# The delta rule's levels in two head halves, and the prompt attention as a pipeline of eight stages over nine turns

**Profile.** The page is one execution under the profiler, slowest core; times in us unless marked ns, Lnnn a source line. Parts: engine busy times, 40 slices in busy tenths (PEclk is TensorE's granted clock), DMA queues, the critical chain, the costliest instruction groups (busy, mean ns, idle before and its releaser), DMA issues.

```text
span 1473.1 us, 24357 instructions
## 1 busy us (share of the span) xinstructions
PE 1379.8 (94%) x8677; PEld 1246.2 (85%) x8677; DVE 913.1 (62%) x1493; ACT 665.3 (45%) x1251; POOL 360.2 (24%) x240
## 2 busy tenths in 40 slices
PE   5999999999997999999987878779999999999999
PEld 4999999988786998787876766468999999998787
DVE  4977777644446776647557766644787777754444
ACT  5555555533334553533354332442555555543333
POOL 1555555400000000212121321000455555520000
PEclk9999999999998999999999999889999999999999
DMA  5232222270101422111022025580122222235000
GB/s 172 87 90 87 85 86 87 90 287 0 29 0 34 142 67 90 34 53 49 10 76 84 1 77 190 197 293 2 58 79 86 84 86 86 86 116 205 19 17 36
DMA packets 139255, 127.27 MB, mean 86 GB/s; under 512 B 3782, under 2 KB 107846, under 8 KB 139197
## 3 DMA queue, kind: packets, MB, share of 16 engines
q1 hardware_dynamic: 136684, 117.15, 24.8%
q0 software_dynamic: 2512, 9.34, 1.8%
HBM read 115.83 MB, written 10.39 MB: 86 GB/s over the span
## 4 chain that ended last, share of the span: by engine, by line
PE 85%; DVE 9%; ACT 2%; issue 2%; DMA 1%; POOL 0%; SPq 0%; DVEq 0%; ACTq 0%
PE psum_all L943 23%; PE psum_all L944 23%; PE psum_all L945 22%; PE psum_all L953 6%; PE psum_all L1807 2%; PE psum_all L1820 1%; PE psum_all L513 1%; DMA K_c<-cache_k 1%; ACT pr L2138 1%; PE psum_all L1923 1%; DMA x_tok<-x_prompt 1%; PE psum_all L1812 1%; DVE x_norm L463 0%; PE psum_all L2184 0%; DVE pc L2114 0%
## 5 line engine op out<-in xcount | busy, mean ns | idle before, releaser
L943 PE MATMUL psum_all<-hw_hi,gu_op 128*128 128x320 f32 x1200 | 373.4, 311 | 3.9 <-DVE gu_op L580 3.9
L944 PE MATMUL psum_all<-hw_lo,gu_op 128*128 128x320 f32 x1200 | 371.7, 310 | 0.0
L945 PE MATMUL psum_all<-hw_hi,gu_op 128*128 128x320 f32 x1200 | 369.1, 308 | 0.0
L943 PEld LDWEIGHTS psum_all<-hw_hi,gu_op 128*128 128x128 f32 x1200 | 226.8, 189 | 4.8 <-DVE gu_op L580 4.3
L945 PEld LDWEIGHTS psum_all<-hw_hi,gu_op 128*128 128x128 f32 x1200 | 226.7, 189 | 0.0
L944 PEld LDWEIGHTS psum_all<-hw_lo,gu_op 128*128 128x128 f32 x1200 | 226.4, 189 | 0.0
L828 POOL TENSOR_TENSOR w_sum<-raw_gu 128x512 f32<-128x512 f32 x80 | 141.2, 1765 | 224.9 <-DVE gu_op L595 219.1
L595 DVE TENSOR_TENSOR gu_op<-w_sum,gu_op 128x512 fp32r<-128x512 f32 x160 | 160.6, 1005 | 56.5 <-ACT gu_op L591 51.4
L943 PE MATMUL psum_all<-wd_hi,a_hi 128*128 128x512 f32 x440 | 171.4, 390 | 1.7 <-DVE x_tok L961 1.7
L616 DVE TENSOR_TENSOR a_lo<-aT,a_hi 128x640 fp32r<-128x640 f32 x88 | 72.6, 825 | 160.4 <-ACT a_hi L608 160.4
L945 PE MATMUL psum_all<-wd_hi,a_lo 128*128 128x512 f32 x440 | 171.2, 389 | 0.0
(11 more groups left out here) (363 smaller groups left out, 2476.5 us busy)
## 6 DMA issues: line engine op xcount, KB each, us to landing
raw_gu<-ffn_w_gu SPq DMA_DIRECT2D x80, 512.0 KB, 4.6
wd<-ffn_w_down SPq DMA_DIRECT2D x2, 4096.0 KB, 21.1
raw_b<-w_in SPq DMA_DIRECT2D x8, 1024.0 KB, 5.3
K_c<-cache_k SPq DMA_DIRECT2D x8, 1024.0 KB, 8.7
V_c<-cache_v SPq DMA_DIRECT2D x8, 1024.0 KB, 5.5
wd<-ffn_w_down SPq DMA_DIRECT2D x2, 3584.0 KB, 12.3
raw_cv<-w_in SPq DMA_DIRECT2D x13, 512.0 KB, 4.0
wd<-ffn_w_down SPq DMA_DIRECT2D x6, 1024.0 KB, 5.1
```

What stands on the lines that cost most here:

```text
L943: nc.tensor.matmul(out, lhs_hi, rhs_hi, start=start, stop=False, skip_group_check=True)
L944: nc.tensor.matmul(out, lhs_hi, rhs_lo, start=False, stop=False, skip_group_check=True)
L945: return nc.tensor.matmul(out, lhs_lo, rhs_hi, start=False, stop=stop, skip_group_check=True)
```

**Starting point.**

| what | value |
|---|---|
| median of 3 runs | 1472.61 us |
| the profiled execution | 1474.93 us |
| its span in the trace | 1473.1 us |
| PE busy | 1379.8 us, 94% |
| DVE busy | 913.1 us, 62% |
| ACT busy | 665.3 us, 45% |
| POOL busy | 360.2 us, 24% |
| mean granted TensorE clock | 0.979 |

**Computes.**

```python
# group A, per block of frames and head: solve a unit lower triangular system
A = jnp.where(strict, bc[..., None] * kk * dec, 0.0) + jnp.eye(chunk, dtype=jnp.float32)
sol = lax.linalg.triangular_solve(A, rhs, left_side=True, lower=True, unit_diagonal=True)
u0, w = sol[..., :DV], sol[..., DV:]
def step(S, inp):
    u0_i, w_i, qk_i, qd_i, kd_i, gl_i = inp
    u = u0_i - jnp.einsum('bhck,bhkv->bhcv', w_i, S)
    o = jnp.einsum('bhck,bhkv->bhcv', qd_i, S) + jnp.einsum('bhcs,bhsv->bhcv', qk_i, u)
    S = S * gl_i[..., None, None] + jnp.einsum('bhck,bhcv->bhkv', kd_i, u)
    return S, o

# group B, prompt: query tiles of 128 rows, keys up to the end of the row's 64-frame chunk
def diff_attention(q, k, v, mask, lam):
    s = jnp.einsum('bqhmd,bshmd->bhmqs', q, k, preferred_element_type=jnp.float32) * (DIFF_DK ** -0.5)
    if mask is not None:
        s = jnp.where(mask, s, -jnp.inf)
    p = jax.nn.softmax(s, axis=-1)
    p = p[:, :, 0] - lam * p[:, :, 1]
    return jnp.einsum('bhqs,bshv->bqhv', p.astype(v.dtype), v)
```

**Patch.** The levels go in two halves of two heads, `a` = 0 and 1, with a PSUM bank for each half. The second half runs one turn behind the first. Where the kernel before transposed into bank 6 and let DVE copy `Rm`, and copied `Xm` on ACT, the corner's product and the transpose of `Tm` now stand in one bank and one ACT copy of 512 columns moves both to `XR`, per half; DVE keeps the subtraction, 256 columns a half. A tile takes one turn more (22, the last 14).

The prompt attention is cut into eight stages spread over nine turns. A new unit starts every two turns for the first twelve units, every three turns for the last four, and its scores alternate between banks 0/1 and 2/3. The scale of the first map's probabilities is moved to the copy of the output (`inv_sum`), so that one DVE pass over the probabilities is left instead of two. The prompt attention takes 44 turns.

```diff
--- before.py
+++ after.py
...
+        inv_sum = late.put("inv_sum", [P, 4, MAPS])
-        Rm, nwT, u_sb, S_p = (g2.put(n, H4) for n in "Rm nwT u_sb S_p".split())
+        XR = g2.put("XR", [P, 2, 2, 2, P])
+        Xm, Rm = XR[:, :, 0], XR[:, :, 1]
+        Xh, Rh = (lambda h, w=w: XR[:, h // 2, w, h % 2, :] for w in range(2))
+        nwT, u_sb, S_p = (g2.put(n, H4) for n in "nwT u_sb S_p".split())
         tx_at = g2.at
-        Tm, Xm = g2.put("Tm", H4), g2.put("Xm", H4)
+        Tm = g2.put("Tm", H4)
...
-        UPB = [sum(2 * (v - 1) - 1 for v in LV[:t]) for t in range(TT + 1)]
         XB = [sum(v - 1 for v in LV[:t]) for t in range(TT + 1)]
+        nth_half = lambda t, l, a: 2 * (XB[t] + l - 1) + a + 1
+        HALF_BANK = (5, 6)
+        in_halves = lambda ap: ap.rearrange("p (a b) d -> p a b d", b=2)
...
             n = LV[t] - 1
+
+            def update(l, a):
+                dve.wait_ge(N["level_mm"], nth_half(t, l, a))
+                out = XR[:, a, 1] if l == n else Tm[:, 2 * a:2 * a + 2, :]
+                V.tensor_tensor(out, out, b4(HALF_BANK[a])[:, 0:2], ALU.subtract)\
+                    .then_inc(N["level_upd"], 1)
+
             for l in range(1, n + 1):
-                u = UPB[t] + 2 * (l - 1)
                 if l > 1:
-                    dve.wait_ge(N["t0"], XB[t] + l)
-                    V.tensor_copy(Rm[:], b4(6)).then_inc(N["level_upd"], 1)
-                yield
-                dve.wait_ge(N["level_mm"], XB[t] + l)
-                if l == 1:
-                    dve.wait_ge(N["t0c"], t + 1)
-                else:
-                    dve.wait_ge(N["level_upd"], u)
-                if l < n:
-                    V.tensor_tensor(Tm[:], Tm[:], b4(5), ALU.subtract).then_inc(N["level_upd"], 1)
-                else:
-                    V.tensor_tensor(Rm[:], Rm[:], b4(6), ALU.subtract).then_inc(N["level_upd"], 1)
-                yield
+                    update(l - 1, 1)
+                yield
+                update(l, 0)
+                yield
+            update(n, 1)
+            yield
             yield
...
-            act.wait_ge(N["t0"], XB[t] + 1)
-            nc.scalar.activation(Tm[:], b4(6), ACT.Copy).then_inc(N["t0c"], 1)
+            act.wait_ge(N["t0"], t + 1)
+            nc.scalar.activation(Tm[:], b4(7), ACT.Copy).then_inc(N["t0c"], 1)
             yield
             for l in range(1, LV[t]):
-                act.wait_ge(N["x_mm"], XB[t] + l)
-                nc.scalar.activation(Xm[:], b4(7), ACT.Copy).then_inc(N["x_copied"], 1)
-                yield
-                yield
+                for a in range(2):
+                    act.wait_ge(N["x_mm"], nth_half(t, l, a))
+                    src = b4(HALF_BANK[a])
+                    if l == 1:
+                        copy = nc.scalar.activation(XR[:, a, 0], src[:, 0:2], ACT.Copy)
+                    else:
+                        copy = nc.scalar.activation(XR[:, a], in_halves(src), ACT.Copy)
+                    copy.then_inc(N["x_copied"], 1)
+                    yield
+            yield
             act.wait_ge(N["w_mm"], t + 1)
...
-                    pool.wait_ge(N["x_mm"], XB[t] + i - 2)
...
+            pe.wait_ge(N["masked"], 2 * t + 1)
             for h in range(HEADS):
-                last = nc.tensor.transpose(psum[6][:, hc(h)], Rm[:, h, :], ident)
+                last = nc.tensor.transpose(psum[7][:, hc(h)], Rh(h), ident)
             last.then_inc(N["t0"], 1)
...
             n = LV[t] - 1
-            for l in range(1, n + 1):
-                pe.wait_ge(N["ct"], CTB[t] + l + 1)
+
+            def corner(l, a):
+
+                if a == 0:
+                    pe.wait_ge(N["ct"], CTB[t] + l + 1)
                 if l == 1:
                     pe.wait_ge(N["t0c"], t + 1)
+                    pe.wait_ge(N["masked"], 2 * t + 2)
                 else:
-                    pe.wait_ge(N["level_upd"], UPB[t] + 2 * (l - 1) - 1)
-                for h in range(HEADS):
-                    last = nc.tensor.matmul(psum[7][:, hc(h)], CT[l % 2][:, h, :], Tm[:, h, :],
-                                            start=True, stop=True)
+                    pe.wait_ge(N["level_upd"], nth_half(t, l - 1, a))
+                out = psum[HALF_BANK[a]]
+                for i in range(2):
+                    last = nc.tensor.matmul(out[:, hc(i)], CT[l % 2][:, 2 * a + i, :],
+                                            Tm[:, 2 * a + i, :], start=True, stop=True)
+                if l > 1:
+                    for i in range(2):
+                        last = nc.tensor.transpose(out[:, hc(2 + i)], Tm[:, 2 * a + i, :], ident)
                 last.then_inc(N["x_mm"], 1)
+
+            def correction(l, a):
+
+                pe.wait_ge(N["x_copied"], nth_half(t, l, a))
+                for i in range(2):
+                    x, r = Xh(2 * a + i), Rh(2 * a + i)
+                    last = nc.tensor.matmul(psum[HALF_BANK[a]][:, hc(i)], r if l < n else x,
+                                            x if l < n else r, start=True, stop=True)
+                last.then_inc(N["level_mm"], 1)
+
+            for l in range(1, n + 1):
+                corner(l, 0)
                 if l > 1:
-                    for h in range(HEADS):
-                        last = nc.tensor.transpose(psum[6][:, hc(h)], Tm[:, h, :], ident)
-                    last.then_inc(N["t0"], 1)
-                yield
-                pe.wait_ge(N["x_copied"], XB[t] + l)
-                if l > 1:
-                    pe.wait_ge(N["level_upd"], UPB[t] + 2 * (l - 1))
-                for h in range(HEADS):
-                    if l < n:
-                        last = nc.tensor.matmul(psum[5][:, hc(h)], Rm[:, h, :], Xm[:, h, :],
-                                                start=True, stop=True)
-                    else:
-                        last = nc.tensor.matmul(psum[6][:, hc(h)], Xm[:, h, :], Rm[:, h, :],
-                                                start=True, stop=True)
-                last.then_inc(N["level_mm"], 1)
-                yield
-            pe.wait_ge(N["level_upd"], UPB[t + 1])
+                    correction(l - 1, 1)
+                yield
+                correction(l, 0)
+                corner(l, 1)
+                yield
+            correction(n, 1)
+            yield
+            pe.wait_ge(N["level_upd"], nth_half(t, n, 1))
...
@@ -2047,18 +2072,39 @@
 
         UNITS = [(qt, h) for qt in range(4) for h in range(HEADS)]
 
+        START = [2 * u if u < 12 else 26 + 3 * (u - 12) for u in range(len(UNITS))]
+        AT_TURN = {at: u for u, at in enumerate(START)}
+        (SCORES, MAXIMUM, PROBS, COMBINE, TURN, TURNED, VALUES, OUT) = (0, 1, 2, 3, 5, 6, 7, 8)
+
+        def att_turns(stages):
+
+            for turn in range(START[-1] + OUT + 1):
+                for stage, do in stages:
+                    if turn - stage in AT_TURN:
+                        do(AT_TURN[turn - stage])
+                yield
+
+        def values_out(u):
+
+            if UNITS[u][0] < 3:
+                return psum[4][:, 3 * P:4 * P]
+            return psum[2 * ((u + 1) % 2)][:, 0:P]
+
         def att_pe(pe):
             def scores(u):
                 qt, h = UNITS[u]
                 n = P * (qt + 1)
-                if u:
-                    pe.wait_ge(N["probs"], 2 * u)
+                if u >= 2:
+                    pe.wait_ge(N["probs"], 2 * (u - 1))
+                if u >= 15:
+                    pe.wait_ge(N["pv_copied"], u - 2)
                 for m in range(MAPS):
                     rows = slice(DK * m, DK * m + DK)
-                    nc.tensor.matmul(psum[m][:, 0:n], qT[rows, h, qt * P:(qt + 1) * P],
+                    bank = psum[2 * (u % 2) + m]
+                    nc.tensor.matmul(bank[:, 0:n], qT[rows, h, qt * P:(qt + 1) * P],
                                      kTn[rows, h, 0:n], start=True, stop=False,
                                      skip_group_check=True)
-                    last = nc.tensor.matmul(psum[m][:, n - 64:n], late_neg[rows, :],
+                    last = nc.tensor.matmul(bank[:, n - 64:n], late_neg[rows, :],
                                             late_one[rows, :], start=False, stop=True,
                                             skip_group_check=True)
                 last.then_inc(N["sc_mm"], 1)
@@ -2068,82 +2114,98 @@
                 pe.wait_ge(N["pcomb"], u + 1)
                 if u:
                     pe.wait_ge(N["p_copied"], u)
+                if u >= 2:
+                    pe.wait_ge(N["pv_copied"], min(u, 12) - (u < 12))
                 for k in range(qt + 1):
-                    last = nc.tensor.transpose(psum[2][:, hc(k)], pc[:, hc(k)], ident)
+                    last = nc.tensor.transpose(psum[4][:, hc(k)], pc[:, hc(k)], ident)
                 last.then_inc(N["p_tr"], 1)
 
             def values(u):
                 qt, h = UNITS[u]
                 pe.wait_ge(N["p_copied"], u + 1)
-                if u:
+                if qt == 3:
```

(144 more changed lines are left out.)

**Estimate beforehand.** Projection matmuls fill PE until about 757 us, then both chains run on latency. About 20 us gross, less 3 for uncovered turns and 8 for cached attention, was summed to a gain of 9, to 1463 us, range 1451 to 1474.

**After the run.** Change in run time: -0.48%.

The kernel after took 1462.83 us (median of 6 runs, 1461.81 to 1465.50), the kernel before 1470.03 us (6 runs, 1467.50 to 1473.03); the ratio is 0.9952, with a 95% interval of 0.9933 to 0.9971, so about 7 us less. The profiled executions were 1462.42 us after and 1474.93 us before. That one of before lies 4.9 us above its median, so the two traces differ by more than the medians do, and a difference of one or two us between stretches of them proves nothing.

The account below looks back on a forecast made before the run.

Parts of the forecast that it names:

- Levels nearly alone, less two turns that leave the projection's cover: Tile 2: a level falls from 4.5 to 3.0 us, five levels gain some 7 us; two uncovered turns cost 3 us.
- Levels beside attention: Tile 3: PE still does all its products; a level falls from 5.3 to 4.5 us, six levels gain 4 to 5.
- The last tile: Its preparation and three levels beside 512-key units: 2.4 us a turn for 2.9, 9 us over 18 turns.
- Five more turns of cached attention with nothing beside them, 8 us: At the end: 44 prompt-attention turns for 34, delta chain only 5 longer; about 5 turns at 1.7 us lost, 8 us.
- The way to the other side: ACT and DVE latencies limit levels to 1 us gain each, ten added turns outweigh it: about 1479 us; slower given 0.15.

**Why the prediction was right, and where its terms were off.**

**The outcome.** Predicted was 1463 us, from 1472.6; measured were 1462.83 us, ratio 0.9952 (0.9933 to 0.9971), from a kernel before that has a median of 1470.03 us over six runs. So the forecast gain of 9.6 us was 7.2, and that the two times agree within 0.2 us is in part luck. The main cause of the gain is that the levels of the delta rule repeat faster where nothing of the projection covers them: about 3.4 us (3.2 at best) instead of 4.5 nearly alone, and 4.0 instead of 5.3 beside an attention unit of 384 keys. From the projection's end to the copy of the cached attention's output the traces have 220.3 us before and 211.2 after. In this stretch tile 2's levels gain 4.4 us, tile 3's 10.8 and the last tile 3.0; 9.1 us are given back (1.4 between the tiles, 1.6 in the streams' states, 6.1 in the rest of the cached attention), mostly by added turns.

**Levels nearly alone, less two turns that leave the projection's cover.** The prediction put a level at 3.0 us and tile 2's gain at 7 us, and took 3 us off for the two turns. The four repeats that can be compared took 3.75, 3.17, 3.44 and 3.17 us for 4.44, 4.44, 4.51 and 4.51, so a level gained 1.1 us and not 1.5. Between the same two borders tile 2's levels took 25.78 us for 34.14, 8.4 less, but 4.0 us of the old stretch were still projection; that is the other side of the two turns, which made the tile start about 3 us later. Counted from the projection's end, tile 2's levels took 25.7 us for 30.1, 4.4 less, where the two terms say 4 together. The mechanism is right, one half's products do run under the other's copy and subtraction, but it needed the rest of the change too: with the halves alone the same stretch took 31.0 us.

**Levels beside attention.** The prediction said 4.5 us a level and 4 to 5 us for tile 3. Measured 3.96 us and 10.8 us (40.06 to 29.26). The term was too small by half, and its reason was incomplete. It credited the halves and PE's work. With the halves alone such a level took 4.9 to 5.0 us and tile 3's levels took 41.4 us, no gain at all; with the attention's eight stages and their single pass but the old levels (44 turns for 34) a level took 4.96 us. Two chains meet in each pair of turns, the level's and the attention unit's. In the first of these kernels DVE waits 1.56 us for the attention's exponentials, in the second 1.75 us for the level's products: shortening either chain left the pair at about 5 us, set by the other. Only with both shortened does the pair fall to 4.0 us. Part of the 10.8 us is not the repeat itself: undisturbed repeats account for about 6.5 us (an estimate, five times 5.26 less 3.96). One repeat of before took 7.55 us while GpSimd multiplied `z`, where after the change it took 4.51, and the granted clock was 0.87 in this stretch before and 0.94 after.

**What shortens the attention's chain.** The prediction did not price the fold of the softmax scale into the output's copy, which takes one DVE pass of 0.42 us away. In the old order of the work that pass was on the path: the fold alone gave a level of 4.87 us and a kernel of 0.9966 (0.9945 to 0.9987) of before; with the stages it is hidden, and the full change without the fold had a ratio of 0.9945 (0.9928 to 0.9963), the same as with it within the intervals. Halves and fold without the stages gave 4.59 us a level and 0.9913 (0.9885 to 0.9942).

**The last tile.** The prediction expected 9 us from its preparation and its three levels beside the 512-key units: 2.4 us a turn for 2.9, over 18 turns. Measured, from the product that ends tile 3's levels to the one that ends tile 4's, 44.85 us before (15 turns, 3.0 us each) and 41.88 after (16 turns, 2.6 each): 3.0 us. The term was mis-sized: a turn did get shorter, by 0.4 us, but there are 15 of them and not 18, and the one that is added takes half of the gain back. Nor do the tile's levels stand beside the 512-key units. Before the change the prompt attention had ended (873.37 us) when they began, at 874.74; after it only the late stages of the last two units stand beside them, and then the cached attention. They took 16.83 us and 16.68. The too small term of tile 3 and this too large one offset each other, which is luck: some 20 us gross less 3 for the two turns were predicted, and 18.2 measured from the projection's end.

**Five more turns of cached attention with nothing beside them, 8 us.** The stretch from the output norm's start to the end of the cached attention grew by 6.1 us (44.53 to 50.63), and the streams' states before it by 1.6. Right, and shown by the turn count in eight kernels, from one trace each. "Turns left" are VectorE's after the one in which the output norm starts. The prediction had some 27 before the change where there are 25, so its 47 us over them were 1.8 us a turn and not 1.7. The last column runs from the projection's end to the copy of the cached attention's output.

| kernel | turns left | us | us a turn | from the projection's end, us |
|---|---|---|---|---|
| halves alone | 20 | 33.30 | 1.67 | 215.8 |
| halves and fold, no stages | 20 | 34.31 | 1.72 | 205.4 |
| before | 25 | 44.53 | 1.78 | 220.3 |
| fold alone | 25 | 41.41 | 1.66 | 213.5 |
| full change | 30 | 50.63 | 1.69 | 211.2 |
| full change without the fold | 30 | 49.17 | 1.64 | 212.4 |
| stages and fold, old levels | 35 | 58.87 | 1.68 | 228.6 |
| full change, every unit three turns apart | 40 | 66.29 | 1.66 | 223.0 |

From 20 to 40 turns the stretch grows by 32 to 33 us, 1.6 us a turn. With every unit three turns apart, the same work in ten turns more, the kernel took 1476.22 us, 1.0025 (1.0003 to 1.0047) of before: slower than the full change, and no faster than the kernel before. It ran its loads at 212 GB/s in this stretch, for 248 before the change, so there is no sign that loads are the cause.

**What the halves do by themselves.** The halves alone had a ratio of 0.9968 (0.9950 to 0.9986), though neither tile's levels got shorter. They add a turn to each tile, so that five more turns of the cached attention are covered. The time from the projection's end to the output norm grew by 6.6 us with these five turns (182.4 us for 175.8), and the rest of the cached attention fell by 11.2 (33.30 us for 44.53). The same count of turns that the stages make worse, the halves make better.

**The way to the other side** was that the latencies of ACT and DVE would let the levels gain only 1 us each, 3.5 us a level nearly alone, while ten turns were added. The first half came about: the levels nearly alone gained 1.1 us. But beside attention they gained 1.3, and the added turns cost 8 us and not 17, because the halves' own turns cover half of them. With the old levels the ten turns are not covered: stages and fold made the kernel 1.0069 (1.0043 to 1.0096) of before, and 15 us slower than the fold alone (1481.86 us for 1466.89). On top of the halves the stages bring a ratio from 0.9968 to 0.9945, a gain whose intervals overlap; on top of halves and fold they bring it from 0.9913 to 0.9952, which is no gain.

**What stays open.** Whether halves and fold without the stages beat the full change: 0.9913 and 0.9952 have overlapping intervals (0.9885 to 0.9942 and 0.9933 to 0.9971) and were not measured side by side. Against the full change without the fold, measured beside it, it took 1460.53 us for 1465.36, and the runs of the two overlap. The stages without the fold on the old levels were not measured. What ends a level's 4.0 us in the full change was not isolated either. Weight loads fill 80% of tile 3's stretch, which only argues for PE.

**What to carry to other kernels.**

Where two chains of steps are interleaved turn by turn, a turn lasts as long as the longer of the two, so shortening one of them shows little until the other is shortened as well; measure each part alone and both together before crediting either. Spreading a stage over more turns is not free: every turn that the other chain cannot fill costs a full turn at the end (1.6 us here), so count turns on both sides; a turn added to the chain that ends first is worth as much. When stretches of two traces are compared, check that the same work lies between the borders: here 4.0 of 8.4 us in the first stretch were the other chain's. And look for a pass that can be folded into a copy which is made anyway: here it was worth as much by itself (ratio 0.9966) as the halves by themselves (0.9968), at a few lines of code.

**What the hardware showed.**

A DVE subtraction with a PSUM operand takes 0.69 us for 512 columns and 0.42 us for 256: 0.27 us go with the 256 columns, and I estimate some 0.15 us a piece that do not. These durations overlap with the next instruction. In the kernel with the halves alone the pass behind a 256-column subtraction starts 0.33 us after it (821.75, then 822.08 us), and in the one with the fold alone the pass behind 512 columns starts 0.61 us after it (820.97, then 821.58). So two halves hold DVE for about 0.66 us where the whole held it for 0.61, an estimate from these starts. That small price was paid by the copy of `Rm` (0.69 us), which left DVE for ACT. The Trainium skill, "Perfetto Trace Analysis", section "Optimizing Scalar/DVE Operations", gives about 125 ns of engine time per DVE instruction on PSUM, and about twice that as the profiled latency. Both are more than these rows leave beside the columns, 0.06 and 0.15 us, and the rows decide.

DVE passes between SBUF tiles were slowed to 1.4 to 1.6 us, from 0.42 and 0.62, while GpSimd multiplied `z` (128x512, float32), in the kernel before and in the one after. No run moved that GpSimd work, so what it costs in all is not shown.

ACT's copy of 512 columns takes 0.60 us whether they are one product of four heads, or the product and the transpose of two. Putting both in one bank made two copies on two engines (0.60 us on ACT and 0.69 on DVE) into two of ACT's (1.20 us), and ACT had the room: it was busy for 17.90 of 29.26 us in tile 3's levels.
